# A gated decoder layer on 8 cores: the v rows' bias moved from TensorE to VectorE, their normalisation from VectorE to ScalarE

## The chip, the cores and the metric

The kernel runs on the 8 cores of one Trainium2 chip. Every core runs the same program on its own data (one prompt of 2048 positions and 16 running sequences of 8 new positions each) and never waits for another core. The metric is the device time of the slowest core in microseconds. "Before" was run three times: 1177.61 us in the median, 1177.1 to 1179.33.

## The reference, cut to what matters

One layer of a decoder with width 1024. Only the part around the change is written out; `mixed` goes on into a product and a gate, and everything else (the convolution branch, the gates, the feed-forward part) is left out.

```python
h = rmsnorm(x, g_norm1) * (1.0 + sc1) + sh1
proj = h @ w_in + b_in                 # 6 parts of 1024 columns; u and v are the first two
z = gelu(proj[..., :2 * W_A])
u, v = split(z)
v = layernorm(v, ln_v_g, ln_v_b)       # over the 1024 columns of one position
mixed = einsum('gts,bcsgd->bctgd', tril(w_s), v in chunks of 128 positions) + b_s
a = (u * mixed) @ w_pa + b_pa
chunk_v = v[:, last chunk]             # an output
```

The change is about the bias of v inside `b_in`, which has one value for each of 1024 columns, and about the subtraction of the mean and the product with 1/sqrt(variance + eps) inside `layernorm`.

## The kernel before, in words

A core holds 2176 positions (2048 of the prompt and 128 of the running sequences). Most products keep channels on the partitions and positions in the columns, so that a bias is one value per partition. The v part is the other way round, because its rows are mixed over positions: 17 tiles of 128 positions (`V_ORDER`, line 65) by 1024 channels. There a bias is a row that is the same on all partitions. Before, TensorE adds it: for each half of a tile (512 columns) a first product of the constant `SEL` (two rows of ones) with two rows of `BR` that sum to the bias (line 534), then eight products over the input channels (line 539).

The five engines run one program each, in an order that is written out by hand; semaphores alone couple them. The stages, in TensorE's order: first norm and modulation; the gated unit of the convolution branch (40 units), with the first 8 of 16 convolution rounds from unit 31 on (`CONV_G`); **the v stage**, 17 tiles with the other 8 rounds, one behind every odd step up to 15 (`CONV_V`, lines 75, 526 to 542); the u stage, 40 units with the mixing products (lines 545 to 590); then the two output branches, the output projection, the feed-forward part and the last norm.

A convolution round on TensorE has 24 products of 128 columns and 24 of 64. VectorE follows it with two adds of 128x512, one of 16x512 and, for the round after next, three of eight scalings of the taps (`spread`, lines 1090 to 1121); ScalarE has the other five scalings and a DMA that stores the previous round's sample rows, 16 KB (`store_sample`, line 836). VectorE's third add waits until the store of two rounds before has landed (line 1117).

The v stage before, step i (tile `V_ORDER[i]`):

- TensorE waits until the gelu of step i - 2 has read its PSUM buffer (there are two, `PS[i % 2]`), makes the tile, and a round if i is odd.
- ScalarE makes the gelu from PSUM into one of three row buffers `VR` (line 886), then its part of a round.
- VectorE takes the statistics of step i (`row_stats`, two halves and an aggregate), then normalises step i - 1 into `nB` (`v_rows`, line 1182), then has an output operation at steps 8, 9, 11 and 12 (`v_output`), then its part of a round. Tiles 15 and 16 (steps 4 and 5) are normalised into an f32 buffer first, since they are outputs.
- GpSimd makes 1/sqrt(variance + eps) in two operations of one column (`rsqrt`, line 1452).

Behind the stage TensorE makes the first u unit, the sums for the mixing bias (`mix_sums`, four products), the second u unit, and then waits for `mix_bias(0)` of VectorE (line 581): eight operations that need a copy by ScalarE (`BSB`, line 894). The first mixing product needs all 17 normalised tiles.

Weight panels (512 KB each) come by GpSimd's DMA queue into a ring of 8 slots; panel n waits until panel n - 8 has been used (`free`, line 1424). Panels 8 to 15 are asked for in the last part of the gated unit's stage (line 1522), panels 16 to 19 behind GpSimd's last `rsqrt` (line 1529). Panel 13 (`N_U[1]`) is used from the u stage's unit 10 on. SP's queue carries the exchange of the convolution's input (`fetch`, line 1603), the small outputs and the broadcast rows.

```python
UB, MB = (4, 5, 0, 1), (6, 7, 2, 3)
for u in range(NG):                      # the u stage on TensorE
    if u >= 4:
        e.wait_ge(a_ug, u - 3)
    elif u >= 2:
        e.wait_ge(v_bt, 1)               # mix_bias(0)
    ...
    if u == 0:
        mix_sums()
    if u >= 2:
        mix(u - 2)
```

Of the kernel before, what the change touches and what calls it, by code (L numbers as in the profile page):

```python
# [5 lines left out]
F32 = mybir.dt.float32  # L6
# [135 lines left out]
def build():  # L142
# [12 lines left out]
    rows = din("rows", [4, D])  # L155
# [43 lines left out]
    rsc = at("rsc", [128, NTT], F32, o); o += 96  # L199
    negh = at("negh", [128, NTT], F32, o); o += 96  # L200
# [50 lines left out]
    SEL = at("sel", [128, 128], BF16, OFF_S + 14336)  # L251
# [5 lines left out]
    CVO = [at(f"cvo{i}", [128, D], F32, OFF_RB + 4096 + i * 4096) for i in range(2)]  # L257
    LVG = at("lvg", [128, D], F32, OFF_RD + 12288)
# [55 lines left out]
    d_wsf = sem("d_wsf"); d_lvg = sem("d_lvg"); d_lvb = sem("d_lvb"); d_taps = sem("d_taps"); v_cvm = sem("v_cvm"); d_cv = sem("d_cv")  # L314
# [5 lines left out]
    p_ident = sem("p_ident"); p_mask = sem("p_mask"); v_const = sem("v_const"); v_one = sem("v_one"); v_br = sem("v_br"); v_sel = sem("v_sel"); a_cT = sem("a_cT")  # L320
# [9 lines left out]
    p_ws = sem("p_ws"); pe_v = sem("pe_v"); a_v = sem("a_v"); v_mv = sem("v_mv"); p_rsv = sem("p_rsv"); v_nb = sem("v_nb"); v_cvo = sem("v_cvo")  # L330
# [50 lines left out]
    def pe_program(e):  # L381
# [176 lines left out]
        def mix(u):  # L558
# [6 lines left out]
            if u == 0:  # L565
                e.wait_ge(v_nb, NTT)
# [192 lines left out]
    def act_program(e):  # L759
# [231 lines left out]
    def dve_program(e):  # L991
# [19 lines left out]
        e.memset(BR, 0.0).then_inc(v_sel, 1)  # L1011
        e.memset(SEL, 0.0).then_inc(v_sel, 1)
        e.wait_ge(v_sel, 2)
        e.memset(SEL[0:2, :], 1.0).then_inc(v_sel, 1)
        def bias_rows():

            e.wait_ge(p_ident, 2)
            e.wait_ge(d_rows, 32)
            for p in (0, 32):
                seq.on(e.tensor_scalar(out=negm[p:p + 2, :], in0=ident32[p:p + 2, p + 1:p + 2], scalar1=-1.0, scalar2=None, op0=ALU.mult))  # L1020
                n = seq.on(e.tensor_copy(out=BRT[p:p + 2, :], in_=BRF[p:p + 2, :]))
                e.wait_ge(v_seq, n)
                stt(BR[p:p + 2, :], BRT[p:p + 2, :], negm[p:p + 2, 0:1], BRF[p:p + 2, :], ALU.mult, ALU.add).then_inc(v_br, 1)
# [158 lines left out]
        def v_rows(i):  # L1182
            tt = V_ORDER[i]
            vr = VR[i % 3]
            dst = nB[:, tt, :, :].rearrange("p k t -> p (k t)")
            e.wait_ge(p_rsv, i + 1)
            mean, r = mv[:, i % 2, 0:1], rstd[:, i:i + 1]
            if tt == 1:
                for j in range(4, KC):
                    e.wait_ge(d_gf[j], 16)  # L1190
            elif tt == 13:
                e.wait_ge(d_xg[4], 16)
                e.wait_ge(d_xg[5], 16)
            elif tt == 15:
                e.wait_ge(a_tw, 10)
            elif tt == 8:
                e.wait_ge(d_xg[6], 16)
                e.wait_ge(d_xg[7], 16)
            elif tt == 6:
                e.wait_ge(a_tw, 16)  # L1200
            elif tt == 2:
                e.wait_ge(d_cv, 32)
            if tt < 15:
                ts(dst, vr, mean, r, ALU.subtract, ALU.mult).then_inc(v_nb, 1)
                return
            n = seq.on(ts(CVO[tt - 15], vr, mean, r, ALU.subtract, ALU.mult))
            e.wait_ge(v_seq, n)
            e.tensor_copy(out=dst, in_=CVO[tt - 15]).then_inc(v_nb, 1)
# [208 lines left out]
    def pool_program(e):  # L1417
# [34 lines left out]
        def rsqrt(col, src, s1, s2, op0, op1, done, k=1):  # L1452

# [318 lines left out]
```

## Time and profile before

| | |
|---|---|
| median of 3 runs (lowest to highest) | 1177.61 us (1177.1 to 1179.33) |
| the profiled execution's own time | 1175.68 us |
| its span on the slowest core (core 4) | 1174.6 us (the 8 cores: 1171.9 to 1174.6) |
| mean granted clock of TensorE on that core | 0.984 |
| busy share of the span: TensorE, VectorE, ScalarE, GpSimd | 95%, 49%, 35%, 20% |
| the v stage in the span | about 199.8 to 283.6 us |
| in that stretch (83.9 us) busy: TensorE, VectorE, ScalarE, GpSimd | 82.58, 60.73, 34.26, 23.06 us |

The profile is of one execution. The span runs from the first to the last instruction of a core, and the execution's own time is 1.1 us more. A granted clock of 1.00 is 2.4 GHz, of 0.50 is 1.2 GHz. Busy shares say little on their own: what a stage costs is set by the engine that the others wait for in it. In the rows, PE is TensorE's product and PEld its weight load, DVE is VectorE, ACT ScalarE, POOL GpSimd; the name with q is the engine's instruction queue, which issues the DMAs. A matmul's duration contains its way through the array; from start to start 512 columns take 0.216 us.

### The profile page before, as it was taken

The page shows a single profiled execution, that of the slowest core. Times are in us where ns is not written, and L with a number is a line of the kernel's source. Part 1 is how long each engine was busy: PE and PEld are TensorE (multiplying, and loading weights), DVE is VectorE, ACT ScalarE, POOL GpSimd, SP SyncE. Part 2 cuts the span into 40 slices and gives each one's busy share as a digit, 9 for nine tenths or more (in the row PEclk, how much of TensorE's full clock was granted, in tenths as well). Part 3 has the DMA queues.
Part 4 walks back from the last instruction along what each step waited for, and adds up shares of the span by engine and source line. Part 5 has one row for each costly group of instructions (what it writes and reads, how often), then busy time and mean ns, then how long its engine had stood idle before and what let it go on. Part 6 is the DMA issues. An engine that isn't in the chain of part 4 may idle for free.

```text
span 1174.6 us, 19869 instructions; the slowest of 8 cores (1171.9 to 1174.6 us)
## 1 busy us (share of the span) xinstructions
PE 1117.7 (95%) x7001; PEld 621.8 (53%) x7070; DVE 573.7 (49%) x1086; ACT 408.5 (35%) x670; POOL 234.5 (20%) x301
## 2 busy tenths in 40 slices
PE   3699997999999999999999999999999999999996
PEld 1244575555555555555554545555555555555455
DVE  2556755787874454344446864222233222222488
ACT  3258544442332555612125763111000111111333
POOL 3234110233662000011116600100000000000443
PEclk9699999999999999999999999999999999999998
DMA  9996496502421222466674043611233221111034
GB/s 212 172 254 108 116 194 125 107 33 53 73 32 25 37 37 36 95 140 101 101 142 125 3 70 46 106 25 25 43 51 48 46 37 25 25 25 26 1 144 162
DMA packets 44296, 94.78 MB, mean 81 GB/s; under 512 B 21508, under 2 KB 24836, under 8 KB 43272
## 3 DMA queue, kind: packets, MB, share of 16 engines
q0 software_dynamic: 14400, 51.39, 28.7%
q1 hardware_dynamic: 25624, 34.52, 10.1%
q10 hardware_dynamic: 4176, 7.60, 1.9%
q8 instruction: 59, 0.97, 0.3%
q14 instruction: 37, 0.30, 0.1%
HBM read 129.28 MB, written 17.04 MB: 125 GB/s over the span
## 4 chain that ended last, share of the span: by engine, by line
PE 88%; DMA 4%; DVE 3%; issue 2%; ACT 1%; POOL 0%; ACTq 0%; DVEq 0%; POOLq 0%
PE ps L386 81%; PE ps L539 5%; DMA xs<-xt 3%; DMA csd<-cvs 2%; PE ps L383 1%; DVE xs L995 1%; DVE x1b L998 1%; DVE xm L995 1%; PE ps L534 0%; DVE stg L998 0%; POOL acx L1471 0%; DVE ps L1049 0%; ACT L770 0%; DVE ps L1333 0%; DVE bt L998 0%
## 5 line engine op out<-in xcount | busy, mean ns | idle before, releaser
L386 PE MATMUL ps<-h,W 128*128 128x384 bf16 (+1 forms) x1739 | 323.6, 347 | 1.9 <-DVE act L995 0.8
L386 PE MATMUL ps<-hT,W 128*128 128x384 bf16 (+1 forms) x1573 | 317.8, 350 | 7.1 <-ACT hT L770 2.8
L386 PEld LDWEIGHTS ps<-h,W 128*128 128x128 bf16 x1760 | 171.7, 98 | 152.1 <-issue 1.8
L386 PEld LDWEIGHTS ps<-hT,W 128*128 128x128 bf16 x1600 | 153.5, 98 | 133.9 <-issue 12.0
L1422 POOL DMA_DIRECT2D W<-wp x90 | 48.6, 545 | 681.8 <-PE ps L386 657.9
L995 DVE TENSOR_TENSOR act<-ps,sg 128x384 bf16<-128x384 f32 (+1 forms) x110 | 67.1, 611 | 234.1 <-PE ps L386 230.7
L770 ACT ACTIVATE sg<-ps 128x384 f32<-128x384 f32 (+1 forms) x110 | 58.5, 532 | 323.9 <-PE ps L386 323.6
L386 PE MATMUL ps<-act,W 128*128 128x384 bf16 (+3 forms) x956 | 162.2, 330 | 0.7
L386 PEld LDWEIGHTS ps<-act,W 128*128 128x128 bf16 x968 | 91.1, 98 | 72.8 <-issue 2.0
L998 DVE SCALAR_TENSOR_TENSOR x1b<-ps,modT,x1b 128x512 f32<-128x512 f32 (+3 forms) x128 | 77.4, 608 | 92.3 <-PE ps L386 92.0
L770 ACT ACTIVATE sgt<-ps,vecT 128x384 bf16<-128x384 f32 (+1 forms) x80 | 49.3, 623 | 151.1 <-PE ps L386 125.2
L539 PE MATMUL ps<-W,hT 128*128 128x512 bf16 x272 | 64.3, 379 | 1.3 <-issue 1.3
L386 PE MATMUL ps<-nB,W 128*128 128x384 bf16 (+1 forms) x320 | 65.4, 347 | 0.0
L386 PE MATMUL ps<-S,W 128*128 128x384 bf16 (+1 forms) x320 | 65.4, 347 | 0.0
L998 DVE SCALAR_TENSOR_TENSOR SA<-ps,vecT,sgt 128x384 bf16<-128x384 f32 (+1 forms) x40 | 26.8, 670 | 72.1 <-PE ps L386 40.2
L998 DVE SCALAR_TENSOR_TENSOR stg<-ps,vecT,sig 128x512 bf16<-128x512 f32 (+3 forms) x48 | 40.3, 859 | 40.7 <-ACT sig L770 21.2
L386 PE MATMUL ps<-SA,W 128*128 128x384 bf16 (+1 forms) x320 | 59.6, 347 | 0.0
L998 DVE SCALAR_TENSOR_TENSOR ps<-ps,vecT,sgt 128x384 f32<-128x384 f32 (+1 forms) x40 | 27.1, 678 | 65.8 <-PE ps L386 59.0
L770 ACT ACT_TABLE_LOAD x36 | 46.2, 1283 | 19.1 <-PE ps L386 7.7
L770 ACT ACTIVATE tw<-taps,mask 128x384 bf16<-128x384 bf16 x80 | 42.2, 602 | 29.7 <-PE ps L386 18.5
L386 PEld LDWEIGHTS ps<-SA,W 128*128 128x128 bf16 x320 | 31.3, 98 | 28.7 <-issue 1.6
L386 PEld LDWEIGHTS ps<-nB,W 128*128 128x128 bf16 x320 | 31.3, 98 | 27.5
(124 smaller groups left out, 1059.6 us busy)
## 6 DMA issues: line engine op xcount, KB each, us to landing
W<-wp POOLq DMA_DIRECT2D x74, 512.0 KB, 9.2
W<-wp POOLq DMA_DIRECT2D x16, 352.0 KB, 4.9
xs<-xt SPq DMA_DIRECT2D x6, 768.0 KB, 15.6
xg<-stg ACTq DMA_DIRECT2D x8, 576.0 KB, 7.3
x<-xg SPq DMA_DIRECT2D x8, 576.0 KB, 8.4
x1b<-xt SPq DMA_DIRECT2D x3, 1536.0 KB, 17.5
adaw<-wada POOLq DMA_DIRECT2D x8, 512.0 KB, 33.7
x1b<-xt SPq DMA_DIRECT2D x2, 2048.0 KB, 18.8
```

The costliest lines, as they stand in the source:

```text
L383: return e.transpose(out, in_, ident32)
L386: return e.matmul(out, lhsT=lhsT, rhs=rhs, start=k == 0, stop=k == last)
L539: ins = e.matmul(o_, lhsT=hT[:, k, tt * 128:(tt + 1) * 128], rhs=wide(n)[:, k % 4, :], start=False, stop=k == KC - 1)
L770: return e.activation(out=out, in_=in_, func=func, **kw)
L995: return e.tensor_tensor(out=out, in0=in0, in1=in1, op=op)
L998: return e.scalar_tensor_tensor(out=out, in0=in0, scalar=scalar, in1=in1, op0=op0, op1=op1)
L1422: e.dma_start(out=WR[n % NRING][:, 0:w], in_=wp[n][:, 0:w]).then_inc(d_w[n % NRING], 16)
```

## The change

TensorE's bias products go, and with them `SEL` and the first pair of `BR`'s rows. The bias comes by one DMA, broadcast to 128 partitions, into `VB`, which borrows the ring slot of panel 13; VectorE adds it from PSUM into the row buffer, and that add frees the PSUM buffer. ScalarE makes the gelu in place. VectorE takes the statistics of step i - 1 ahead of the add of step i. GpSimd makes a third one-column operation, minus the mean times 1/sqrt. ScalarE normalises step i - 2 behind the gelu of step i, as an Identity with a scale and a bias column. Panel 13 is loaded when all 17 adds are done. Cut, in the order of the file:

```diff
-    rows = din("rows", [4, D])
+    rows = din("rows", [2, D])
+    b_v = din("b_v", [1, D])
...
+    nmr = at("nmr", [128, NTT], F32, o); o += 96
...
+    VB = at("vb", [128, D], F32, WOFF + (N_U[1] % NRING) * 4096)
...
 # TensorE, v stage
-        e.wait_ge(v_sel, 3)
-        e.wait_ge(v_br, 2)
+        e.wait_ge(v_br, 1)
         for i, tt in enumerate(V_ORDER):
             if i >= 2:
-                e.wait_ge(a_v, i - 1)
+                e.wait_ge(v_va, i - 1)
...
-                e.matmul(o_, lhsT=SEL, rhs=BR[:, h * 512:(h + 1) * 512], start=True, stop=False)
...
-                    ins = e.matmul(o_, lhsT=hT[:, k, tt * 128:(tt + 1) * 128], rhs=wide(n)[:, k % 4, :], start=False, stop=k == KC - 1)
+                    ins = mm(o_, hT[:, k, tt * 128:(tt + 1) * 128], wide(n)[:, k % 4, :], k, KC - 1)
...
         def mix_sums():
             e.wait_ge(p_ws, 3)
-            e.wait_ge(a_v, NTT)
+            e.wait_ge(v_va, NTT)
...
             if u == 0:
-                e.wait_ge(v_nb, NTT)
+                e.wait_ge(a_nb, NTT)
...
 # ScalarE
+        def v_rows(i):
+            tt = V_ORDER[i]
+            vr = VR[i % 3]
+            dst = nB[:, tt, :, :].rearrange("p k t -> p (k t)")
+            e.wait_ge(p_rsv, i + 1)
+            ...
+            if tt >= 15:
+                act(CVO[tt - 15], vr, AF.Identity, bias=nmr[:, i:i + 1], scale=rstd[:, i:i + 1])
+            act(dst, vr, AF.Identity, bias=nmr[:, i:i + 1], scale=rstd[:, i:i + 1]).then_inc(a_nb, 1)
+
         for i in range(NTT):
-            e.wait_ge(pe_v, i + 1)
-            if i >= 3:
-                e.wait_ge(v_nb, i - 2)
-            elif i == 0:
-                e.wait_ge(pe_cs, 8)
-            act(VR[i % 3], PS[i % 2], AF.Gelu_apprx_tanh).then_inc(a_v, 1)
+            e.wait_ge(v_va, i + 1)
+            act(VR[i % 3], VR[i % 3], AF.Gelu_apprx_tanh).then_inc(a_v, 1)
+            if i >= 2:
+                v_rows(i - 2)
             if i in CONV_V:
                 conv_round(CONV_V[i])
+        v_rows(NTT - 2)
+        v_rows(NTT - 1)
         store_sample(15)
...
 # VectorE
-        e.memset(BR, 0.0).then_inc(v_sel, 1)
-        e.memset(SEL, 0.0).then_inc(v_sel, 1)
-        e.wait_ge(v_sel, 2)
-        e.memset(SEL[0:2, :], 1.0).then_inc(v_sel, 1)
...
+        def v_stats(i):
+            e.wait_ge(a_v, i + 1)
+            if i >= 2:
+                e.wait_ge(p_rsv, i - 1)
+            row_stats(VR[i % 3], i % 2, mv[:, i % 2, :]).then_inc(v_mv, 1)
+
         for i in range(NTT):
-            e.wait_ge(a_v, i + 1)
-            row_stats(VR[i % 3], i % 2, mv[:, i % 2, :]).then_inc(v_mv, 1)
             if i >= 1:
-                v_rows(i - 1)
+                v_stats(i - 1)
+            if i == 0:
+                e.wait_ge(d_vb, 16)
+                e.wait_ge(pe_cs, 8)
+            elif i >= 3:
+                e.wait_ge(a_nb, i - 2)
+            e.wait_ge(pe_v, i + 1)
+            tt_(VR[i % 3], PS[i % 2], VB, ALU.add).then_inc(v_va, 1)
             if i in (8, 9, 11, 12):
                 v_output((8, 9, 11, 12).index(i))
             if i in CONV_V:
                 conv_round(CONV_V[i])
+        v_stats(NTT - 1)
         mix_bias(0)
-        v_rows(16)
         mix_bias(1)
...
 # GpSimd
         for n in range(8, 16):
-            free(n)
-            load(n)
+            if n != N_U[1]:
+                free(n)
+                load(n)
         for i in range(NTT):
             e.wait_ge(v_mv, i + 1)
-            rsqrt(i, mv[:, i % 2, 1:2], EPS, 0.0, ALU.add, ALU.add, p_rsv)
+            ...
+            e.tensor_scalar(out=nmr[:, i:i + 1], in0=mv[:, i % 2, 0:1], scalar1=rstd[:, i:i + 1], scalar2=-1.0, op0=ALU.mult, op1=ALU.mult).then_inc(p_rsv, 1)
+        e.wait_ge(v_va, NTT)
+        load(N_U[1])
         for n in range(16, 20):
             free(n)
             load(n)
...
 # SP
-                e.dma_start(out=BRF[0:2, :], in_=rows[0:2, :]).then_inc(d_rows, 16)
-                e.dma_start(out=BRF[32:34, :], in_=rows[2:4, :]).then_inc(d_rows, 16)
+                e.dma_start(out=BRF[32:34, :], in_=rows).then_inc(d_rows, 16)
...
         for j in range(0, KC, 2):
             gf_store(j)
             gf_store(j + 1)
+            if j == 4:
+                e.wait_ge(pe_ga, glu_last(5) + 1)
+                e.dma_start(out=VB, in_=b_v.partition_broadcast(128)).then_inc(d_vb, 16)
```

The old VectorE `v_rows` goes; the new one keeps its waits for the regions of `nB` that were in use. `bias_rows` on VectorE does one pair of rows in place of two.

## Rows read from the trace of the kernel before

**Rows 1.** The page: the last chain by line, GpSimd's DMA queue, the panels' landing.

```profile
PE ps L386 81%; PE ps L539 5%; DMA xs<-xt 3%; DMA csd<-cvs 2%; PE ps L383 1%; DVE xs L995 1%; DVE x1b L998 1%; DVE xm L995 1%; PE ps L534 0%; DVE stg L998 0%; POOL acx L1471 0%; DVE ps L1049 0%; ACT L770 0%; DVE ps L1333 0%; DVE bt L998 0%
...
q0 software_dynamic: 14400, 51.39, 28.7%
...
W<-wp POOLq DMA_DIRECT2D x74, 512.0 KB, 9.2
```

**Rows 2.** Bias products: the tile `sel` (duration ns, starts us), one step of the chain.

```profile
L534 PEld LDWEIGHTS ps<-BR,sel x34: 95/98/98, 199.7 to 281.7; 128*128 128x128 bf16 x34
...
213.88 0.22 PE ps L534
```

**Rows 3.** Timeline of the v stage: start us, length us, engine, operation, [idle before].

```profile
204.00 1.28 ACT L770 ACT_TABLE_LOAD   x1 [3.53 <-PE ps L539]
...
208.20 0.24 POOL L1454 TENSOR_SCALAR var<-mv 128x1 f32<-128x1 f32 x1 [7.14 <-DVE mv L1173]
208.59 0.58 POOL L1456 TENSOR_TENSOR rstd<-var,negh 128x1 f32<-128x1 f32 x1
...
210.05 1.89 PE L539 MATMUL ps<-W,hT 128*128 128x512 bf16 x8 [0.16 <-issue]
...
217.91 1.02 ACT L770 ACTIVATE vr<-ps 128x1024 f32<-128x1024 f32 x1 [2.92 <-PE ps L539]
...
219.04 1.29 DVE L1171 BATCH_NORM_STATS2 st<-vr 128x6 f32<-128x512 f32 x2 [1.36 <-ACT vr L770]
...
220.00 2.64 ACT L770 ACTIVATE tw<-taps,mask 128x384 bf16<-128x384 bf16 x5 [1.06 <-PE ps L386]
220.06 1.89 PE L539 MATMUL ps<-W,hT 128*128 128x512 bf16 x8 [0.16 <-issue]
220.43 0.21 DVE L1173 BATCH_NORM_AGGREGATE mv<-st 128x2 f32<-128x12 f32 x1
...
221.40 1.28 DVE L995 TENSOR_TENSOR cvt<-ps,cbb 128x512 bf16<-128x512 f32 x2
...
223.20 0.76 DVE L1099 TENSOR_SCALAR tw<-taps,mask 128x384 bf16<-128x384 bf16 x3
```

**Rows 4.** Groups by form: count, busy us, mean ns of one, idle before.

```profile
L770 ACT ACTIVATE hT<-xs,modT 128x512 bf16<-128x512 f32 x8 | 6.4, 810 | 12.2 <-DVE modT L1001 12.2
...
L770 ACT ACTIVATE hT<-xs,modT 128x256 bf16<-128x256 f32 x8 | 4.3, 592 | 1.7 <-DVE xs L995 1.7
...
L1001 DVE TENSOR_SCALAR nB<-vr,mv,rstd 128x1024 bf16<-128x1024 f32 x15 | 12.0, 799 | 0.2 <-issue 0.2
...
L995 DVE TENSOR_TENSOR cvo<-cvo,lvg 128x1024 f32<-128x1024 f32 x2 | 2.4, 1218 | 0.0
```

**Rows 5.** Timeline behind the v stage, up to the panel of unit 10.

```profile
286.33 1.24 ACT L770 ACTIVATE bsb<-ps 128x512 f32<-128x512 f32 x2 [1.18 <-PE ps L386]
...
287.47 2.15 DVE L998 SCALAR_TENSOR_TENSOR bt<-ps,vecT,bsb 128x128 f32<-128x128 f32 x8
...
289.77 1.89 PE L386 MATMUL ps<-hT,W 128*128 128x512 bf16 x8 [1.07 <-DVE bt L998]
...
302.80 1.67 PE L386 MATMUL ps<-hT,W 128*128 128x512 bf16 x7
```

**Rows 6.** Stretches (busy by engine, clock, DMA share); GpSimd's timeline; the chain.

```profile
160.00:188.00 28.00, 22.19 (x272) 15.89 (x270) 13.74 (x31) 13.28 (x26) 2.13 (x5) 1.00 1.03 192
184.20:188.60 4.40, 0.01 (x1) 0.00 (x0) 2.89 (x7) 1.47 (x3) 0.00 (x0) 1.00 1.07 220
189.00:192.30 3.30, 3.30 (x45) 3.02 (x42) 3.30 (x8) 1.23 (x3) 0.00 (x0) 0.50 0.30 52
...
163.20 0.53 POOL L1422 DMA_DIRECT2D W<-wp  x1 [0.77 <-PE ps L386]
...
166.90 18.72 DMA csd<-cvs
```

**Rows 7.** DMA queues from 252 to 258 us: packets, MB, share of 16 engines.

```profile
q1 hardware_dynamic: 144, 0.52, 26.1%
```

More of the change, by code:

```diff
@@ L877, in act_program @@
         stage(7)
-        for i in range(NTT):
-            e.wait_ge(pe_v, i + 1)
-            if i >= 3:
-                e.wait_ge(v_nb, i - 2)
-            elif i == 0:
-                e.wait_ge(pe_cs, 8)
-            act(VR[i % 3], PS[i % 2], AF.Gelu_apprx_tanh).then_inc(a_v, 1)
+        def v_rows(i):
[3 more added lines that the diff above has]
+            e.wait_ge(p_rsv, i + 1)
+            if tt == 1:
+                for j in range(4, KC):
+                    e.wait_ge(d_gf[j], 16)
+            elif tt == 13:
+                e.wait_ge(d_xg[4], 16)
+                e.wait_ge(d_xg[5], 16)
+            elif tt == 15:
+                e.wait_ge(v_tw, 10)
+            elif tt == 8:
+                e.wait_ge(d_xg[6], 16)
+                e.wait_ge(d_xg[7], 16)
+            elif tt == 6:
+                e.wait_ge(v_tw, 16)
+            elif tt == 2:
+                e.wait_ge(d_cv, 32)
+            if tt >= 15:
+                act(CVO[tt - 15], vr, AF.Identity, bias=nmr[:, i:i + 1], scale=rstd[:, i:i + 1])
+            act(dst, vr, AF.Identity, bias=nmr[:, i:i + 1], scale=rstd[:, i:i + 1]).then_inc(a_nb, 1)
+        for i in range(NTT):
+            e.wait_ge(v_va, i + 1)
+            act(VR[i % 3], VR[i % 3], AF.Gelu_apprx_tanh).then_inc(a_v, 1)
+            if i >= 2:
+                v_rows(i - 2)
             if i in CONV_V:
                 conv_round(CONV_V[i])
+        v_rows(NTT - 2)
+        v_rows(NTT - 1)
         store_sample(15)
@@ L1010, in dve_program @@
         e.memset(negh, -0.5).then_inc(v_const, 1)
-        e.memset(BR, 0.0).then_inc(v_sel, 1)
-        e.memset(SEL, 0.0).then_inc(v_sel, 1)
-        e.wait_ge(v_sel, 2)
-        e.memset(SEL[0:2, :], 1.0).then_inc(v_sel, 1)
         def bias_rows():
             e.wait_ge(p_ident, 2)
[L1018 to L1023, printed above, removed]
+            e.wait_ge(d_rows, 16)
+            seq.on(e.tensor_scalar(out=negm[32:34, :], in0=ident32[32:34, 33:34], scalar1=-1.0, scalar2=None, op0=ALU.mult))
+            n = seq.on(e.tensor_copy(out=BRT[32:34, :], in_=BRF[32:34, :]))
+            e.wait_ge(v_seq, n)
+            stt(BR[32:34, :], BRT[32:34, :], negm[32:34, 0:1], BRF[32:34, :], ALU.mult, ALU.add).then_inc(v_br, 1)
         def ada(blk, bk):
@@ L1180, in conv_stats @@
             row_stats(CVT[:, p, :], 2 + p % 2, mvc[:, p, :]).then_inc(v_stc, 1)
[L1182 to L1208, printed above, removed]
         def v_output(step):
@@ L1213, in v_output @@
                 e.wait_ge(d_lvg, 16)
-                e.wait_ge(v_nb, 6)
+                e.wait_ge(a_nb, 6)
             if step < 2:
@@ L1450, in free @@
                     e.wait_ge(pe_fo, NST * (m - N_OUT[0] + 1))
-        def rsqrt(col, src, s1, s2, op0, op1, done, k=1):
-            n = seq.on(e.tensor_scalar(out=var1[:, col:col + 1], in0=src, scalar1=s1, scalar2=s2, op0=op0, op1=op1))
-            e.wait_ge(p_seq, n)
-            e.tensor_tensor(out=rstd[:, col:col + 1], in0=var1[:, col:col + 1], in1=negh[:, 0:1], op=ALU.pow).then_inc(done, 1)
         def add_norm1(b):
@@ L1522, in pool_program @@
         for n in range(8, 16):
-            free(n)
-            load(n)
+            if n != N_U[1]:
+                free(n)
+                load(n)
         for i in range(NTT):
             e.wait_ge(v_mv, i + 1)
-            rsqrt(i, mv[:, i % 2, 1:2], EPS, 0.0, ALU.add, ALU.add, p_rsv)
+            e.tensor_scalar(out=var1[:, i:i + 1], in0=mv[:, i % 2, 1:2], scalar1=EPS, scalar2=0.0, op0=ALU.add, op1=ALU.add).then_inc(p_vr, 1)
+            e.wait_ge(p_vr, 2 * i + 1)
+            e.tensor_tensor(out=rstd[:, i:i + 1], in0=var1[:, i:i + 1], in1=negh[:, 0:1], op=ALU.pow).then_inc(p_vr, 1)
+            e.wait_ge(p_vr, 2 * i + 2)
+            e.tensor_scalar(out=nmr[:, i:i + 1], in0=mv[:, i % 2, 0:1], scalar1=rstd[:, i:i + 1], scalar2=-1.0, op0=ALU.mult, op1=ALU.mult).then_inc(p_rsv, 1)
+        e.wait_ge(v_va, NTT)
+        load(N_U[1])
         for n in range(16, 20):
@@ L1722, in _weights @@
     return {
-        "vecs": vecs, "rows": np.stack([bv, bv, bs, bs]), "wst": wst,
+        "vecs": vecs, "rows": np.stack([bs, bs]), "b_v": bv.reshape(1, D), "wst": wst,
         "ln_v_g": f(inputs["ln_v_g"]).reshape(1, D), "ln_v_b": f(inputs["ln_v_b"]).reshape(1, D),
```

7 lines of the change are left out of this document (3 added, 4 removed).

## The prediction

> **What bounds the kernel now.** First the chain that ended last, by line: 81% of it is products from line 386, and 5% is the v products of line 539 [rows 1]. So an edit is worth what it takes off TensorE's path, unless another engine's chain becomes longer there. Of the removed products the trace has 34, two for each of 17 tiles, and each holds the path for 0.22 us [rows 2]: 34 x 0.216 = 7.3 us, 0.6% of the time. Next the timeline of the v stage. It repeats every two tiles: 220.06 - 210.05 = 10.01 us, two tiles of 18 products and one convolution round [rows 3]. TensorE never stops in it; ScalarE and VectorE wait for it. The question is whether they still do when the bias has left TensorE.
>
> **TensorE's part of a pair** becomes 10.01 - 4 x 0.216 = 9.15 us; a tile is 16 x 0.216 = 3.46, the round 2.24.
>
> **VectorE's part of a pair** is now one chain, because the add of tile i+1 stands behind the statistics of tile i, which wait for its gelu, which waits for its add. The add is not in the trace. Its nearest row is a VectorE add of 128x1024 f32 from SBUF, 1.22 us [rows 4]; the two 512-wide adds from PSUM take 1.28 together, with a start every 0.6 us, so I see no extra price for PSUM [rows 3]. Bounds: 1.1, were its overhead hidden, and 1.36, two of the 512-wide ones at 0.68. I take 1.22, and 1.13 to the next start where the next operation does not need it (the 512-wide ones overlap their neighbour by 0.08 too). The three adds of a convolution round start at 221.40 and its tap products at 223.20, so they take 1.80; the three tap products take 0.70; statistics take 1.39 to the aggregate and 0.13 to the next start, 1.52 [rows 3]. The gelu takes 1.02 from PSUM; from SBUF I take 1.05 (bounds 1.00 and 1.15), with 0.10 and 0.11 us from engine to engine. Odd tile, with its round: 1.13 + 1.80 + 0.70 + 1.52 = 5.15. Even tile: 1.22 + 0.10 + 1.05 + 0.11 + 1.52 = 4.00. Together 9.15, the same as TensorE's pair. In the even tile nothing lies beside the gelu; in the odd one the round does.
>
> **ScalarE's part.** The normalise with two column operands has its nearest rows in the modulation: 592 ns for 256 columns, 810 for 512 [rows 4], so 0.85 ns a column and 1.24 us for 1024 (bounds 1.02, as the gelu, and 1.4). From the end of the odd add to where it can start the next gelu ScalarE needs 0.10 + 0.95 + 1.15 + 2.55 (five tap products [rows 3]) = 4.75, and VectorE offers that tile 5.25 us after it, so ScalarE hides, with 0.5 us to spare. The store of the samples, issued while an activation runs, is hidden too. Only tiles 15 and 16 (steps 4 and 5) have two normalises: step 6 returns its buffer 0.76 us late, and step 7 is late by 0.65 (1.15 more, less the 0.5). The Trainium skill says the opposite of this move: "ScalarE: Activation LUTs", Rules for kernel authors, has adds and multiplies on VectorE, not on ScalarE. The row of the removed normalise, 799 ns against 1.24 us, agrees on the single operation [rows 4]. By the rule the move would cost 17 x 0.44 = 7.5 us, by the chain only the last tile's share, since the other 16 lie beside VectorE's work.
>
> **Start and accumulation.** A tile is seen 0.31 us after its last product (217.91, less 210.05 + 35 x 0.216). The first is now seen at 204.00 [rows 3], so without two bias products add 0 starts at 203.59 and ends at 204.81. The table load of 1.28 us waits for it, as it waits for the tile now [rows 3]. So add 1 starts at 204.81 + 0.10 + 1.28 + 1.05 + 0.11 + 1.52 = 208.87, 1.8 us behind its products. Seven pairs follow: 64.05, less 0.70 (the round at step 13 spreads no taps), plus 2 x 1.13 for the two output operations at odd steps (those at steps 8 and 12 lie beside a gelu), plus 0.76 + 0.65. Add 15 starts at 275.89, add 16 at 275.89 + 1.13 + 1.80 + 1.52 = 280.34; it ends at 281.56. TensorE's last tile is done at 276.5 if never stopped; two PSUM buffers let the add be 3.8 us late and it gets 5.5 late by step 13, so TensorE stands for about 1.7 us and has its last tile at 278.2, well ahead of add 16.
>
> **The way out of the stage.** After add 16: gelu 1.15, statistics 0.11 + 1.60, three small operations of GpSimd with their handovers 1.49 (0.24 and 0.58 in the rows, the third taken as the first [rows 3]; up to 3.0), ScalarE's normalise 0.10 + 1.15, and only behind it, in ScalarE's queue, the copy of the bias row (0.60), then eight bias operations of VectorE (2.15), then the third u product, 0.15. Now the copy, the eight operations and the product follow at 286.33, 287.47 and 289.77, with TensorE idle for 1.07 [rows 5]. After: 281.56 + 8.60 = 290.16. So the stage gives back its 7.3 us and ends **0.4 us later**. TensorE, with 12 products (2.6 us) in those 8.6, is idle for 5.9 us on end. An idle of 4.4 us up to 188.6 was followed by 3.3 us at a granted clock of 0.50, that is 1.2 GHz [rows 6]: I add **1.65 us** (bounds 0 and 2).
>
> **The loads.** Panel 13 gives its slot to the bias. Its load was the sixth of a row of loads that GpSimd issued up to 163.20; in that crowd, with the DMA engines full, TensorE is busy for 22.19 of 28 us: it waits in two places, the second the 4.4 us, for convolution adds that are held by 16 KB sample stores, the second of which took from 166.90 to 185.6 [rows 6]. GpSimd's queue moved 51.39 MB, 98 times a panel's 0.52, in 28.7% of the span, so a panel is 28.7% x 1174.6 / 98 = 3.4 us of all 16 DMA engines [rows 1]. The bias broadcast comes in, on SP ahead of two fetches, which wait for ScalarE's store of their panel anyway and are not issued later; its like, the 512 KB of the layer norm's offset, took 26.1% of 6 us, 1.6 us [rows 7]. The first store lands about 1.6 later, the second 3.4 - 1.6 = 1.8, say 2, earlier, and TensorE resumes **2.0 us earlier** (bounds 3.7 earlier, with the clock's loss there gone too, and 1.6 later). Panel 13 is now issued behind GpSimd's last small operation at 286, at 9.2 us to land (median) [rows 1] and needed at 302.8 + 2 [rows 5]: hidden by 9 us; the four panels behind it are needed much later. If that cover were gone, each microsecond of its landing would be TensorE's.
>
> **Nothing:** three memsets and half of the bias rows' work fall away on VectorE at the start and in the gate stage, where later waits for ScalarE absorb them; one small DMA less on SP. The first mixing products wait for the last normalised tile, complete at 287.2, ahead of 290.2.
>
> **Sum:** +0.4 + 1.65 - 2.0 = +0.05. The profiled execution took 1175.68 us, 1.93 under the median 1177.61 of the runs; so the changed kernel would take 1175.7 in such an execution; on the median the sum gives 1177.7 us. A measurement of this kernel tells 0.2%, 2.4 us, from no change.
>
> **Rivals.** (1) *The broadcast meets the stores.* It is issued at 165, while the first store waits, and its time is added to both stores, whereas panel 13 was the last of its row and may hardly have stood before the second. Then +1.6 in place of -2.0: 0.4 + 1.65 + 1.6 = +3.65, 1181.3 us, slower. It decides if the second store lands after 185.6 + 1. For: the DMA engines are full from 160 to 188; against: less is moved in all. The Trainium skill, "DMA: Bandwidth & Descriptors", Queues, rings and completion order, lets each DMA engine go round its queues packet by packet, which would favour this rival. (2) *VectorE keeps up.* If a pair of its chain took 0.5 us less (bn statistics and adds closer together), TensorE would set the pace to the last tile: add 16 ends at 278.0, the third u product is at 286.6, 3.2 early; -3.2 + 1.65 - 2.0 = -3.5, 1174.1. For: the two pairs are equal on paper; against: a start 1.8 late, the two output operations. (3) *VectorE's pair is longer*, by 0.4 us in waits and PSUM reads: 8 x 0.4 = 3.2, 1180.9. For: every handover is on its chain. (4) *A table load at every change between gelu and normalise*: 34 x 1.28 = 44 us, 1221. Against: the bias copies stand between gelus with no load between.
>
> **Chances:** forecast 0.50, (1) 0.17, (2) 0.20, (3) 0.12, (4) 0.01. Of the forecast's own 0.50, 0.06 falls below the 0.2% line on account of the loads. Faster 0.26, slower 0.17 + 0.12 + 0.01 = 0.30, the same 0.44. The range reaches past rival 2 to 1173.0 and past rivals 1 and 3 to 1183.0; the forecast alone has 1175.3 to 1180.
>
> **What would show it.** In the changed kernel: a VectorE add of about 1.22 us and a ScalarE normalise of about 1.24; a pair near 9.15 us at first; the last add 3 us or more after the last v product; TensorE idle 5 to 6 us before the third u product and then at half clock; no table load inside the stage but the first; the second waited-for sample store at about 183.7. The forecast is wrong if TensorE waits for the adds early in the stage, if the wait before the third u product is near 1 us, or if the sample stores move by more than 3.

## The result and the profile after

The changed kernel took 1185.16 us (median of 4 runs, 1184.63 to 1186.39) beside 1177.86 for the kernel before: ratio 1.0062, interval 1.0044 to 1.0079, **7.3 us slower**. The forecast was 1177.7 with a range up to 1183.0; it missed. Timed again in two later comparisons (chips 13 and 6), the same kernel was at 1.0041 (1.0028 to 1.0054) and 1.0038 (1.0026 to 1.0050), about 4.6 us slower: inside the range, but where rival 1 stands and not where the forecast does. In some executions, of before and of variants alike, the cores of one die show a lower granted clock and take some per cent longer; all ratios, and all times that are compared here, leave those out.

The span of each core (profile after, us and mean granted clock), of the slowest and two others:

```profile
core 0: 1183.7 us, clock 0.978
...
core 4: 1177.4 us, clock 0.982
...
core 7: 1175.0 us, clock 0.984
```

Before, the eight lay between 1171.9 and 1174.6. The slowest core sets the time, and it lies 5.2 us above the mean of the eight here and 1.3 above it before, so part of the loss is that the cores differ more. The new operations, grouped by form (count, busy us, mean ns, idle before), on core 0:

```profile
L1019 DVE TENSOR_TENSOR vr<-ps,vb 128x1024 f32<-128x1024 f32 x17 | 20.8, 1222 | 2.3 <-PE ps L388 1.6 <-ACT nB L770 0.7
L770 ACT ACTIVATE nB<-vr,nmr,rstd 128x1024 bf16<-128x1024 f32 x17 | 20.8, 1229 | 1.1 <-POOL nmr L1529 1.1
L770 ACT ACTIVATE vr<-vr 128x1024 f32<-128x1024 f32 x17 | 18.0, 1057 | 25.9 <-DVE vr L1019 25.9
```

The add from PSUM, priced 1.22 by an add from SBUF [rows 4], took 1.222; the normalise, priced 1.24 by interpolation [rows 4], 1.229; the gelu from SBUF 1.057 for 1.05. The three prices were right. So was nearly all of the v stage. Its timeline (start us, length us, engine, operation, [idle before]), core 0, at its two ends:

```profile
209.09 1.22 DVE L1019 TENSOR_TENSOR vr<-ps,vb 128x1024 f32<-128x1024 f32 x1 [1.64 <-PE ps L388]
210.39 1.28 ACT L770 ACT_TABLE_LOAD   x1 [4.36 <-DVE vr L1019]
211.69 1.06 ACT L770 ACTIVATE vr<-vr 128x1024 f32<-128x1024 f32 x1
...
214.36 1.20 DVE L1019 TENSOR_TENSOR vr<-ps,vb 128x1024 f32<-128x1024 f32 x1
...
286.45 1.23 DVE L1019 TENSOR_TENSOR vr<-ps,vb 128x1024 f32<-128x1024 f32 x1
...
287.77 1.06 ACT L770 ACTIVATE vr<-vr 128x1024 f32<-128x1024 f32 x1 [2.27 <-DVE vr L1019]
...
289.00 1.29 DVE L1190 BATCH_NORM_STATS2 st<-vr 128x6 f32<-128x512 f32 x2 [1.32 <-ACT vr L770]
...
291.87 0.27 POOL L1529 TENSOR_SCALAR nmr<-mv,rstd 128x1 f32<-128x1 f32 x1 [0.18 <-POOL rstd L1527]
292.23 1.24 ACT L770 ACTIVATE nB<-vr,nmr,rstd 128x1024 bf16<-128x1024 f32 x1 [1.13 <-POOL nmr L1529]
...
293.37 1.06 ACT L770 ACTIVATE bsb<-ps 128x512 f32<-128x512 f32 x2
294.05 4.23 DVE L1022 SCALAR_TENSOR_TENSOR bt<-ps,vecT,bsb 128x128 f32<-128x128 f32 x16 [3.46 <-ACT bsb L770]
...
296.36 3.57 PE L388 MATMUL ps<-hT,W 128*128 128x512 bf16 x8 [5.37 <-DVE bt L1022]
```

From the first add to the last: 286.45 - 209.09 = 77.36 us, forecast 76.75. From the end of the last add, 287.68, to the third u product: 8.68, forecast 8.60. The eight products of the third u unit stood in [rows 5] with 1.07 us of idle before them; now it is 5.37, and they take 3.57 in place of 1.89. The clock column (it follows the five busy times) says why:

```profile
289.00:295.50 6.50, 1.99 (x9) 0.70 (x8) 2.94 (x9) 5.37 (x7) 3.80 (x8) 0.92 0.07 6
295.50:299.00 3.50, 2.64 (x7) 1.02 (x8) 2.78 (x11) 0.10 (x1) 0.00 (x0) 0.50 1.10 179
299.00:303.00 4.00, 4.00 (x22) 1.98 (x21) 0.83 (x2) 1.00 (x2) 1.16 (x1) 0.72 1.02 133
```

A granted clock of 0.50 is 1.2 GHz; in the 6.5 us before that TensorE had worked 1.99. From the third u product to the end of the span it is 1183.7 - 296.36 = 887.34 us, before 1174.6 - 289.77 = 884.83: 2.5 more on this core.

What is left lies ahead of the stage. VectorE's waits from 160 to 200 us (total, times, longest) and the chain there, core 0:

```profile
DVE cvs L1019 <- DMA csd<-cvs: 16.0, 2, 10.3
```

```profile
168.58 22.56 DMA csd<-cvs
```

The second sample store took 18.72 us before [rows 6] and takes 22.56 now: it ends at 191.1, where 183.7 was forecast. Core 0 adds up. Its first add is at 209.09; the rows of before, less the two bias products, would have it at 203.59 (+5.5, of which 1.7 lies ahead of the first convolution sample operation). The stage and its way out take 87.27 - 86.18 = +1.1, the rest +2.5. Together that is 9.1, the difference of the spans (the rows of before are those of its slowest core, 4).

As all cores differ, I cut every span in three and took the mean over the eight cores of the profiled execution: **A**, from VectorE's first convolution sample operation to the start of ScalarE's last sigmoid of the gated unit (the loads' stretch); **B**, from there to the first bias operation (v stage and way out); **C**, from there to the end.

| kernel (chip) | ratio, interval | A | B | C |
|---|---|---|---|---|
| before | 1 | 44.1 | 87.6 | 887.3 |
| changed | 1.0062, 1.0044 to 1.0079 | 45.5 | 88.6 | 889.1 |
| c1 changed, loads as before (7) | 1.0028, 1.0017 to 1.0040 | 44.0 | 89.0 | 889.1 |
| c2 changed, no broadcast (7) | 1.0021, 1.0010 to 1.0031 | 42.7 | 88.9 | 889.1 |
| c3 changed, broadcast late (7) | 1.0015, 1.0006 to 1.0024 | 42.4 | 88.6 | 889.3 |
| c4 before, the change's loads (7) | 1.0003, 0.9994 to 1.0013 | 44.3 | 87.6 | 887.3 |
| d1 changed (13) | 1.0041, 1.0028 to 1.0054 | 46.0 | 88.6 | 889.4 |
| d2 c3 + copies earlier (13) | 0.9995, 0.9987 to 1.0004 | 42.3 | 86.2 | 888.0 |
| d3 d2 + early table load (13) | 0.9985, 0.9976 to 0.9994 | 43.0 | 85.0 | 889.2 |
| d4 c3, normalise on VectorE (13) | 1.0020, 1.0010 to 1.0029 | 43.4 | 90.7 | 887.2 |
| e1 before, loads, broadcast late (2) | 0.9993, 0.9984 to 1.0002 | 42.3 | 87.6 | 887.3 |
| e2 c4 again (2) | 1.0008, 1.0000 to 1.0017 | 44.0 | 87.6 | 887.4 |
| e3 changed, old start (2) | 1.0031, 1.0020 to 1.0042 | 45.2 | 88.9 | 889.3 |
| e4 d3 + copies first (2) | 0.9958, 0.9945 to 0.9971 | 41.6 | 83.9 | 887.2 |
| f1 changed, small part early (6) | 1.0034, 1.0021 to 1.0047 | 44.2 | 88.6 | 889.5 |
| f2 changed (6) | 1.0038, 1.0026 to 1.0050 | 44.6 | 88.6 | 889.3 |
| f3 c3 again (6) | 1.0015, 1.0006 to 1.0023 | 42.5 | 88.6 | 889.2 |
| f4 e4, broadcast early (6) | 0.9980, 0.9971 to 0.9989 | 45.5 | 83.9 | 887.2 |

A, B and C are each of one execution. B and C repeat to a few tenths; A varies by 1 us or more between executions. Against before, the change's own means are A +1.4, B +1.0, C +1.8, and a first sample operation 1.0 later (0.6 and 0.3 in d1 and f2).

### The profile page after: what moved, and what is told of

It is laid out like the page before. It is cut to its first block, busy times and chain, and to the rows that moved or that the text cites. A ratio compares the mean times of both kernels' runs of the same rounds, so it can differ in the third digit from the quotient of the medians.

```text
span 1183.7 us, 19944 instructions; the slowest of 8 cores (1175.0 to 1183.7 us)
## 1 busy us (share of the span) xinstructions
PE 1119.4 (95%) x7036; PEld 619.7 (52%) x7036; DVE 576.3 (49%) x1078; ACT 431.1 (36%) x689; POOL 232.3 (20%) x318
## 4 chain that ended last, share of the span: by engine, by line
PE 82%; DVE 6%; DMA 5%; issue 3%; ACT 2%; POOL 1%; ACTq 0%; DVEq 0%; POOLq 0%
PE ps L388 81%; DMA xs<-xt 3%; DMA csd<-cvs 2%; DVE st L1190 1%; PE ps L385 1%; POOL acx L1467 1%; DVE xs L1019 1%; DVE vr L1019 1%; DVE x1b L1022 1%; DVE cvt L1019 1%; DVE xm L1019 0%; ACT vr L770 0%; ACT sqx L770 0%; POOL nmr L1529 0%; ACT tw L770 0%
## 5 line engine op out<-in xcount | busy, mean ns | idle before, releaser
L388 PE MATMUL ps<-hT,W 128*128 128x384 bf16 (+1 forms) x1600 | 325.0, 353 | 10.9 <-DVE bt L1022 5.4
L388 PE MATMUL ps<-W,hT 128*128 128x512 bf16 x272 | 60.5, 379 | 1.5 <-DVE vr L1019 1.5
L388 PE MATMUL ps<-tw,x 128*128 128x128 bf16 (+1 forms) x512 | 39.0, 218 | 8.7 <-DVE cvt L1019 8.7
```

The lines of the kernel that those rows point to most:

```text
L388: return e.matmul(out, lhsT=lhsT, rhs=rhs, start=k == 0, stop=k == last)
```

## The experiments

Runs that share a letter went to one chip. The first four separate loads and compute.

**c1: the changed kernel with the loads as before.** The add takes the convolution's bias row in place of v's, so v has another bias and every operation its length; nothing is broadcast, and panel 13 is loaded where it was.

```diff
-            tt_(VR[i % 3], PS[i % 2], VB, ALU.add).then_inc(v_va, 1)
+            tt_(VR[i % 3], PS[i % 2], CBB, ALU.add).then_inc(v_va, 1)
...
-            if n != N_U[1]:
-                free(n)
-                load(n)
+            free(n)
+            load(n)
...
-        e.wait_ge(v_va, NTT)
-        load(N_U[1])
...
-            if j == 4:
-                e.wait_ge(pe_ga, glu_last(5) + 1)
-                e.dma_start(out=VB, in_=b_v.partition_broadcast(128)).then_inc(d_vb, 16)
```

> The changed kernel with the loads of before: panel 13 is loaded early again and no bias row is broadcast; VectorE adds the convolution's bias row, which is on chip already, in place of v's, so v has another bias and every operation its length. Theory L (the changed kernel loses most of its 7.3 us because the broadcast of the bias stands in the crowd of loads and delays the sample stores): about 3 us slower than before (2.4 to 3.6), cores within 3 us of each other, the first v tile as early as before. Theory V (VectorE's chain and the way out of the v stage cost it all): still 6 to 8 us slower. Theory P (panel 13's late load is what hurts, in the u stage or in the order of the crowd): about 3 us slower too, but then c2 is 7 slower.

+3.3 us, A as before: the compute part of the change costs about 3, mostly in B and C.

**c2: the same without the broadcast, but panel 13 late.**

> The changed kernel without the broadcast only: panel 13 late as in the change, the convolution's bias row added in place of v's. Theory L: 3 us slower than before less what the missing panel gives back in the crowd, so 0 to 3 us slower. Theory V: 6 to 8 slower. Theory P: 6 to 8 slower.

+2.5 us, A 1.3 shorter than in c1: taking panel 13 out of the crowd does seem to give time back, though the two intervals overlap.

**c3: the whole change, the broadcast issued on SP behind the two fetches.**

```diff
-            if j == 4:
-                e.wait_ge(pe_ga, glu_last(5) + 1)
-                e.dma_start(out=VB, in_=b_v.partition_broadcast(128)).then_inc(d_vb, 16)
             if j < 6:
                 fetch(j)
                 fetch(j + 1)
+            if j == 4:
+                e.wait_ge(pe_ga, glu_last(5) + 1)
+                e.dma_start(out=VB, in_=b_v.partition_broadcast(128)).then_inc(d_vb, 16)
```

> The changed kernel with all its results, the broadcast issued behind the two fetches in SP's queue (at about 184 us in place of 165). Theory L: as c2, 0 to 3 us slower than before, since the two stores that TensorE waited for have nearly landed by then. Theory V and theory P: 6 to 8 slower, as the change.

+1.8 us, and a mean A of 42.4 beside 42.7 with no broadcast: issued some 16 us later, the same 512 KB cost nothing that shows.

**c4: the kernel before with the change's loads alone**, the broadcast at its place and unused.

> The kernel before with the change's loads alone: the bias row is broadcast at the same place (and not used), panel 13 is loaded behind the v stage. Theory L: 3 to 5 us slower than before, with the scatter of the first v tile over the cores that the changed kernel has (201 to 209 us there, 203 to 204 before). Theory V: within 1 us of before. Theory P: 3 to 5 slower, as L; c2 tells them apart.

+0.3 us. Theory L, which the first three runs had borne out, failed here: it gave 3 to 5. Theory V had this run within 1 us, but c1 to c3 at 6 to 8. So no theory fitted all four, and the changed kernel itself had to be timed beside its variants.

**d1: the changed kernel once more.**

> The changed kernel itself once more, beside the kernel before on this chip. The four runs so far contradict each other if its +7.3 us is a property of the kernel: everything but the broadcast's early place costs +1.8 (broadcast late), and the change's loads alone cost +0.3. Theory I (the early broadcast costs 4 to 5 us, but only together with the changed compute): ratio 1.005 to 1.008 here too, +6 to +9 us. Theory S (part of the 7.3 belongs to the chip or hour of that measurement): ratio 1.001 to 1.004, +1.5 to +4.5 us, at most 2.5 above the run with the late broadcast.

+4.8 us, between the two theories: part of the 7.3 did not repeat. (f2, on a third chip, had +4.5.)

**d2: the two copies of the bias row (`bias_copies`) ahead of the last normalise** (on c3).

```diff
         v_rows(NTT - 2)
+        bias_copies()
         v_rows(NTT - 1)
         store_sample(15)
...
-        for kind in range(2):
-            e.wait_ge(pe_bt, kind + 1)
-            act(BSB[kind], bank(2 * kind + 1), AF.Identity).then_inc(a_bsb, 1)
```

> The changed kernel with the broadcast late, and the two copies of the mix bias row on ScalarE put ahead of its normalise of tile 16 in place of behind it. Theory V (the way out of the v stage costs its reading: copies, then eight bias operations, all behind the last normalise, and the half clock after the 5.4 us idle): the eight bias operations start right behind the statistics of tile 16, near 284.8 in place of 287.5 on core 4, the third u product 2.5 to 3.3 us earlier, TensorE's idle before it 2.3 to 3 us, and if the half clock of 4 us after it shrinks too, another 0 to 1.7: 2.5 to 5 us less than with the late broadcast alone, so 0.5 to 3 us under the kernel before. Rival (the first mixing products wait for the normalised tile 16 next and take back what is won): no gain beyond 1 us; that normalise is 1.2 us later and ends at 288.8, the first mixing products are due 1.9 us behind the third u product's start, at 289, so I expect at most 0.3 of this.

0.9995 against c3's 1.0015. B fell by 2.4. The third u unit waits 3.0 us on all cores, and in the profiled execution three of eight cores still have the slow stretch behind it (C 888.6 to 890.1; the other five 887.1 to 887.3).

**d3: and the table load ahead of the stage** (on d2), by a gelu of one column.

```diff
+        act(nmr[:, 16:17], epsT[:, 0:1], AF.Gelu_apprx_tanh)
         for i in range(NTT):
             e.wait_ge(v_va, i + 1)
```

> As the run before, with a gelu of one column on ScalarE ahead of the v stage, so that the table load of 1.28 us stands before the first add and not behind it. If the start of the chain of adds and gelus counts in full: 1.3 us less than the run before. If TensorE sets the pace within the stage from the first tiles on, so that the late start is made up: 0 to 0.4 less. The chain of VectorE has a pair of 9.15 like TensorE's, so nothing makes it up, and I expect 1.0 to 1.3.

B fell by 1.2, nearly the 1.28 of the load: the start of the adds' chain was on the path in full. The time fell by 1.2. After the same 3.0 us of idle all eight cores of the profiled execution had the slow stretch (C 889.2), three of eight in d2's. That need not be the program: d3's profiled execution was the slowest of its eleven (mean of the cores 1172.0 us; the other ten 1169.7 to 1170.9) and had the lowest granted clock, d2's was the fastest of its eleven. I take it that at 3.0 us of idle the clock falls on some cores and not on others, from execution to execution; one profiled execution of each can't show more.

**e4: the copies right behind the last gelu** (on d3), ahead of the normalises of steps 14 to 16.

```diff
+            if i == NTT - 1:
+                bias_copies()
             if i >= 2:
                 v_rows(i - 2)
...
         v_rows(NTT - 2)
-        bias_copies()
         v_rows(NTT - 1)
```

> The run with the late broadcast, the copies ahead of the last normalise and the early table load, with the two copies now ahead of the normalises of tiles 14 and 15 as well, right behind the gelu of tile 16. The copies were what the bias operations of VectorE waited for (1.07 us); now they start right behind the statistics, 1.1 us earlier, and TensorE stands 1.9 us in place of 3.0 before the third u product. In that run 7 of 8 cores had a stretch of lowered clock behind this idle, in the run before it only 2 of 8, so if the idle is what decides, the clock stays up and the end comes 1.1 + 1.6 = 2.7 us earlier, 4 to 5 us under the kernel before; if the clock falls all the same, 1.1 earlier. Rival: the last normalise, 1.1 later, holds the first mixing products, then nothing is won.

**0.9958, 4.9 us under the kernel before** (four executions), and faster than c3 and d3. Its timeline behind the last add, core 0:

```profile
279.27 1.06 ACT L770 ACTIVATE vr<-vr 128x1024 f32<-128x1024 f32 x1 [2.29 <-DVE vr L1022]
...
280.23 1.12 ACT L770 ACTIVATE bsb<-ps 128x512 f32<-128x512 f32 x2
...
281.25 3.72 ACT L770 ACTIVATE nB<-vr,nmr,rstd 128x1024 bf16<-128x1024 f32 x3
281.89 0.21 DVE L1195 BATCH_NORM_AGGREGATE mv<-st 128x2 f32<-128x12 f32 x1
282.06 4.23 DVE L1025 SCALAR_TENSOR_TENSOR bt<-ps,vecT,bsb 128x128 f32<-128x128 f32 x16
...
284.36 1.89 PE L388 MATMUL ps<-hT,W 128*128 128x512 bf16 x8 [1.87 <-DVE bt L1025]
```

The bias operations follow the aggregate without a gap, TensorE stands 1.87 us, the next eight products take 1.89 again, and C is 887.1 to 887.3 on every core. (The expectation's counts of cores with a lowered clock, 7 and 2, are 8 in d3 and 3 in d2 by C.) The rival (mixing products held by the later normalise) did not come: they started at 286.09.

**d4: the normalise back on VectorE** (on c3), between add and statistics; not all of the change's moves, then, only the bias add.

```diff
             tt_(VR[i % 3], PS[i % 2], VB, ALU.add).then_inc(v_va, 1)
+            if i >= 2:
+                v_rows(i - 2)
```

> The changed kernel with the broadcast late and the normalise of the v rows back on VectorE, two tiles behind, between the add and the statistics of a tile; ScalarE keeps the gelu alone. In even tiles the normalise (0.80 us) fits in VectorE's wait for the gelu, in odd tiles it lengthens the chain: a pair of 9.15 + 0.8 = 9.95 us, 7 to 8 pairs, +5.6 to +6.4 in the stage; the way out is shorter by the 2.5 to 3 us of the copies behind ScalarE's normalise, and the idle of TensorE before the third u product falls to under 3. So +2.5 to +4 us over the run with the late broadcast alone. Rival (the normalise hides wholly beside waits of VectorE): no longer than that run, or faster by the way out.

+2.4 us on before, near c3's +1.8, but by another road: B is 2.1 longer than c3's, C 2.1 shorter, since TensorE stands 1.4 us before the third u unit. The timeline shows the even tile, in which the normalise fits in the wait for the gelu, and the odd one, in which it does not:

```profile
224.00 1.20 DVE L991 TENSOR_TENSOR vr<-ps,vb 128x1024 f32<-128x1024 f32 x1
225.12 0.80 DVE L997 TENSOR_SCALAR nB<-vr,mv,rstd 128x1024 bf16<-128x1024 f32 x1
226.52 1.29 DVE L1162 BATCH_NORM_STATS2 st<-vr 128x6 f32<-128x512 f32 x2 [0.60 <-ACT vr L770]
...
228.37 1.22 DVE L991 TENSOR_TENSOR vr<-ps,vb 128x1024 f32<-128x1024 f32 x1 [0.24 <-issue]
229.51 0.80 DVE L997 TENSOR_SCALAR nB<-vr,mv,rstd 128x1024 bf16<-128x1024 f32 x1
230.23 1.28 DVE L991 TENSOR_TENSOR cvt<-ps,cbb 128x512 bf16<-128x512 f32 x2
```

The first add, the last add and the first bias operation, core 0, in c3:

```profile
202.89 1.23 DVE L1019 TENSOR_TENSOR vr<-ps,vb 128x1024 f32<-128x1024 f32 x1 [1.65 <-PE ps L388]
280.24 1.22 DVE L1019 TENSOR_TENSOR vr<-ps,vb 128x1024 f32<-128x1024 f32 x1
287.84 4.23 DVE L1022 SCALAR_TENSOR_TENSOR bt<-ps,vecT,bsb 128x128 f32<-128x128 f32 x16 [3.46 <-ACT bsb L770]
```

and in d4:

```profile
203.79 1.23 DVE L991 TENSOR_TENSOR vr<-ps,vb 128x1024 f32<-128x1024 f32 x1 [1.65 <-PE ps L388]
286.49 1.20 DVE L991 TENSOR_TENSOR vr<-ps,vb 128x1024 f32<-128x1024 f32 x1
290.93 2.16 DVE L994 SCALAR_TENSOR_TENSOR bt<-ps,vecT,bsb 128x128 f32<-128x128 f32 x8
```

From the first add to the last it is 82.70 us in place of 77.35, +5.4 where +5.6 to +6.4 was expected; from the last add to the bias operations 4.44 in place of 7.60, -3.2, also as expected. What the expectation of +2.5 to +4 on c3 left out is the clock, 2.1 us in C; measured is +0.6.

**e1, e2: the kernel before with the change's loads**, broadcast late and early, side by side.

> The kernel before, with the change's loads alone and the broadcast issued behind the two fetches: panel 13 out of the crowd, nothing in its place. The changed kernel pays about 3 us for the broadcast's early place (1.0041 with it, 1.0015 without), the kernel before paid 0.3 for panel 13 out and the broadcast in. Theory A (the price of the early place is the same under both, 1.5 to 2.5 us, and the intervals hid that): 1.2 to 2.0 us under the kernel before here, and the run beside it with the early broadcast 0.3 to 1 over it. Theory B (under the kernel before the early place costs nothing, something of the changed kernel must come together with it): this run equal to the early one within 0.5 us.

> The kernel before with the change's loads alone, the broadcast in its early place, once more, beside its late twin on the same chip. Theory A: +0.3 to +1 us on the kernel before, 1.5 to 2.5 more than the twin. Theory B: equal to the twin within 0.5.

0.9993 and 1.0008: 1.8 us for the early place under the kernel before too (A 42.3 and 44.0). Theory B, which has the two equal, falls; c4's +0.3 was panel 13's gain and the broadcast's price together.

**e3: the change with the start of the kernel before** (memsets, four bias rows, two DMAs).

> The changed kernel, broadcast early as in the change, but with the start of the kernel before: four bias rows in two DMAs, the three memsets and both halves of the bias rows' work are back (unused by the products). Theory A (the start and where the data lies play no part): as the changed kernel, +4.8 to +6 us. Theory B' (what comes together with the broadcast is the start: other addresses in the chip's memory, or other times of the first operations): +2.5 to +3.5.

1.0031, +3.6 us: between the two expected ranges and nearer to that of B'. Its interval holds d1's 1.0041 and reaches down to 1.0020, and A 45.2 is that of the changed kernel (45.5, 46.0, 44.6). So the stretches give the start no part, but the run can't exclude 1 us for it.

**f1, f2, f3: which part of the early broadcast costs.** f1 splits it: 128 columns early, 896 late (and the first add waits for both).

```diff
             if j == 4:
                 e.wait_ge(pe_ga, glu_last(5) + 1)
-                e.dma_start(out=VB, in_=b_v.partition_broadcast(128)).then_inc(d_vb, 16)
+                e.dma_start(out=VB[:, 0:128], in_=b_v[:, 0:128].partition_broadcast(128)).then_inc(d_vb, 16)
             if j < 6:
                 fetch(j)
                 fetch(j + 1)
+            if j == 4:
+                e.dma_start(out=VB[:, 128:D], in_=b_v[:, 128:D].partition_broadcast(128)).then_inc(d_vb, 16)
```

> The changed kernel with the broadcast split: 128 of its 1024 columns early, in the change's place (64 KB written, 128 pieces as before, an eighth of their size), the other 896 columns behind the two fetches. Theory bytes (the early broadcast costs what the DMA engines need for its bytes, in the way of the sample stores): nearly the time of the late broadcast, at most 0.5 us over it. Theory queue (what costs is that a broadcast stands ahead of the two fetches on SP, or its 128 pieces, whatever their size): nearly the changed kernel's time, 2 to 3 us over the late one.

> The changed kernel on this chip, beside its variants: it was +7.3 us where it was first timed and +4.8 in the second place. If the difference between the two belongs to chip or hour, another value between 1.0035 and 1.0065; against the late broadcast on this same chip, 2 to 3 us more.

> The changed kernel with the broadcast behind the two fetches, once more, as the common reference of this call: 1.001 to 1.0025.

1180.6 us with 64 KB early, 1181.3 with 512 KB, 1178.65 with none: **an eighth of the bytes cost about three quarters of the price**, 2.0 of 2.6 us (by A, 1.7 of 2.1). Of the expected theories neither holds alone, but the one that counts bytes, with at most 0.5, is further off. The queues of core 1 from 172 to 176 us (packets, MB, share of 16 engines; q0 is GpSimd's with the panels, q1 SP's, q10 ScalarE's, on which the sample stores stand behind the store of a whole plane), the small part early:

```profile
q0 software_dynamic: 99, 0.39, 80.7%
q1 hardware_dynamic: 97, 0.04, 16.3%
q10 hardware_dynamic: 99, 0.01, 2.3%
```

all of it early:

```profile
q0 software_dynamic: 65, 0.23, 58.6%
q1 hardware_dynamic: 68, 0.28, 39.6%
q10 hardware_dynamic: 65, 0.08, 5.3%
```

and all late:

```profile
q0 software_dynamic: 136, 0.49, 89.2%
q10 hardware_dynamic: 142, 0.16, 13.6%
q1 hardware_dynamic: 5, 0.00, 0.2%
```

In each, the queues that have work all the time move nearly the same number of packets, whatever their size. With two busy queues ScalarE's moved 142 packets in 4 us, with a third 99 or 65; in the mean of the eight cores it is 129 (late) against 97 (small early) and 86 (all early). This fits the rule in the Trainium skill, "DMA: Bandwidth & Descriptors", Queues, rings and completion order, that an engine goes round its queues a packet at a time; that it is the cause of the delay rests on the counts, the times and f1 together. No run varied the number of pieces (128 in all), so whether fewer, larger ones would cost less is not shown. The second sample store on the same core, from the chain, is 20.09 us long with the small part early, 20.48 with all early, 17.60 with none:

```profile
166.25 20.09 DMA csd<-cvs
```

```profile
165.04 20.48 DMA csd<-cvs
```

```profile
166.12 17.60 DMA csd<-cvs
```

In the mean of the eight cores the longest store takes 19.0, 20.0 and 17.0 us, and VectorE waits 12.4, 13.2 and 10.4 us for the stores (small early, all early, late). The fetches behind the broadcast play no part that I can see: they wait for ScalarE's store of their plane, and the first is issued 12 to 20 us after the first sample operation in all three.

**f4: e4 with the broadcast early.**

> The fastest version so far (broadcast late, bias copies right behind the last gelu, table load ahead of the stage; 0.9958 on the last chip) with the broadcast put back in its early place. The early place alone then costs what separates this from 0.9958: theory A, additive, 2 to 3 us, so 0.9975 to 0.9985; if a later start of the v stage also stretches something behind it (a clock stretch, a store), 4 or more, 1.000.

0.9980: 2.6 us more than e4, in A alone (B 83.9 and C 887.2 in both). The price adds to whatever the rest of the kernel does.

## Why the prediction missed

- **The step that failed is the term for the loads, -2.0 us: it had the wrong sign.** I set the broadcast's bytes (1.6 us of the engines) against those of panel 13 (3.4) and took the difference as what the second store gains. Panel 13 out of the crowd gives back only 0.8 us (e1, 0.9993; in A, 1.3 from c1 to c2 and 1.8 in e1), not 3.4; why so little is not shown. The broadcast early costs 1.8 (e2 against e1), 2.6 (f2 against f3), 2.6 (f4 against e4, two chips) and 3.1 (d1 against c3, two chips). Net +1.0 to +2.3 where I had -2.0. Rival 1 named the mechanism and had the sign (+1.6 for the loads, 1181.3 us), and its sign was seen: the second store of core 0 landed at 191.1, past 186.6. That 1.6 lies so near is in part luck: it was the broadcast's bytes alone, with nothing for the panel, and both sizes were off. I gave this rival 0.17, for "less is moved in all". That argument counted bytes, and by the packet counts the store's turn comes by packets.
- **The stage and its way out, +0.4: too small by 0.6.** B is +1.0. On core 0, 0.6 of the excess is in the stage (77.36 for 76.75) and 0.1 in the way out (8.68; the terms that I listed for it add up to 8.50, and I wrote 8.60). TensorE's pair, ScalarE's cover and the three durations held. TensorE stood 2.2 us for the adds where I had 1.7, and 1.2 more for one sample operation of a convolution round, which I did not have; neither is on the chain that ends the stage. Rivals 2 and 3 (VectorE's pair shorter or longer by 0.4 to 0.5) did not come, and there was one table load in the stage, so neither did rival 4.
- **The clock, +1.65:** C is +1.8 to +2.1 on the mean (887.3 to 889.1 and 889.4). Right in place and mechanism, a little small; the idle was 5.4 us for 5.9.
- **The rest of the 7.3.** Compute 2.6 to 3.3 (c3 +1.8 plus panel 13's 0.8; c1 +3.3) and loads 1.0 to 2.3 make 3.6 to 5.6, and d1 and f2 measured +4.8 and +4.5. In the first comparison there are 2.5 us more. There the slowest core lies 4.8 to 5.2 us over the mean of the eight in each of the four executions, against 2.0 in d1 and 2.8 in f2 (means of 4 and 5 executions). What spread the cores there is **open**, and no term of the forecast was about such a spread.
- **Open too:** the price of the early place was 1.8 under the kernel before and 2.6 to 3 under the changed one (A: 44.3 and 44.0 against 45.5, 46.0 and 44.6). The intervals overlap, and no run settled whether that is a real difference.
- **The rule against the move** (the Trainium skill, "ScalarE: Activation LUTs", Rules for kernel authors): the single operation is dearer on ScalarE, 1.229 us for 0.799, as the rule has it, but the 7.5 us that this would cost did not come; d4, which puts the normalise back on VectorE, pays 5.4 us in the chain of the stage and is no faster than c3 (1.0020, 1.0015).
- **The gap in the reasoning that mattered most for the design:** I wrote down that the copies stand behind the last normalise in ScalarE's queue and priced it, and did not ask what it would cost to put them ahead. It was 3.5 us of B (2.4 in d2, 1.1 from d3 to e4) and about 2 of clock in C.

## What to carry to other kernels

Where a small, waited-for transfer shares the DMA engines with large ones, ask how many queues have packets and how many packets stand before it, not how many bytes; a 64 KB broadcast in 128 pieces cost three quarters of what one of 512 KB did. When an engine is relieved, look at the queue order of the other engines at the end of the stage: what was free to be late before may now stand behind a long chain. And an idle stretch of TensorE can be paid twice, once as idle and once in the clock behind it: from d3 to e4 1.1 us less of it went with a C shorter by 2.0 in the profiled executions.

## What I had not expected of the hardware

- The packet counts of the busy DMA queues are equal to within a few (99, 97, 99; 65, 68, 65; 136, 142), with mean packets from about 0.1 KB to 4 KB on them.
- After the same 3.0 us wait before the third u unit the slow stretch of the clock appeared on three cores of eight in one profiled execution and on eight in another (d2, d3); after 1.9 on none (e4, f4), after 5.4 on all.
- The same program differed by 2.5 us between comparisons (1.0062 against 1.0041 and 1.0038), with the kernel before beside it each time.
